# GDN's last three gate outputs, computed in 24 parts inside the first eight entries of the solve's loop

### Which function is being tuned?

```python
def gdn_mixer(xn, w_in, conv_w, a_log, dt_bias, o_gain, w_out):
    qkv, z, a, b = jnp.split(xn @ w_in, [GDN_CONV_DIM, GDN_CONV_DIM + GDN_WIDTH, GDN_CONV_DIM + GDN_WIDTH + hv], axis=-1)
    qkv = jax.nn.silu(causal_conv(qkv, conv_w))
    q, k, v = jnp.split(qkv, [hq * d, 2 * hq * d], axis=-1)
    q = jnp.repeat(l2_norm(q.reshape(bsz, s, hq, d)), rep, axis=2) * d ** -0.5
    k = jnp.repeat(l2_norm(k.reshape(bsz, s, hq, d)), rep, axis=2)
    ...
    tri = jnp.where(strict, jnp.einsum('bhnld,bhnmd->bhnlm', kb, kc) * decay, 0.0) + jnp.eye(L, dtype=f32)
    u = lax.linalg.triangular_solve(tri, vb, left_side=True, lower=True)
    w = lax.linalg.triangular_solve(tri, kb * jnp.exp(gc)[..., None], left_side=True, lower=True)
    ...
    _, o_inter = lax.scan(step, state0, xs)
    o = rms_norm(from_chunks(o_inter), o_gain)
    return (o * jax.nn.silu(z)) @ w_out
```

### What does the change do?

The six halves of gate outputs 5, 6 and 7 are taken out from between the spreads and the transposes. They become 24 parts, one contraction tile (three matmuls) each, and the first eight entries of the loop issue three each on TensorE, after the entry's own matmuls. ScalarE copies these three outputs out of their banks without Silu in the loop, at entries 3, 5 and 8, and applies one Silu over all three at turn 5 of the last tile's second group. The spreads use four banks in turn, not two. The weights and the transposed input now stay in place during the first entries: the solve's tiles and key rows move to other places, most of them laid out at 64 columns a head, not 128, and TensorE waits at the start of token tile 1 until the gates are taken. A wait ahead of the high parts of the next weights is gone.

```diff
--- before.py
+++ after.py
@@ -102,6 +102,10 @@
                 turn = n - tt * TILE_TURNS - g * (TILE_TURNS // 2)
                 if 0 <= turn <= SQUARE_TURNS[-1]:
                     yield tt, g, turn
+
+
+GATE_PARTS = [(c, odd, k) for c in (5, 6, 7) for odd in range(2) for k in range(HALF)]
+PARTS_A_TIME = 3
 
 
 def lane(tt, g):
@@ -321,13 +325,17 @@
         def heads(name, offset_kb):
             return sb(name, offset_kb, [P, GDN_V, P])
 
-        key_rows = sb("key_rows", 64, [P, TT, GDN_QK * P])
-        wq = [sb(f"w_and_queries_{m}", (80, 112)[m], [P, GDN_V, 4, CHUNK]) for m in range(2)]
-        k_dec = [heads(f"keys_decayed_{m}", 88 + 4 * m) for m in range(2)]
-        qk_dec = [heads(f"scores_decayed_{m}", 120 + 4 * m) for m in range(2)]
-        solve_tiles = [[heads(f"{n}_{parity}", at + 4 * m) for m, n in enumerate(
-            ("cross_blocks", "inverse_transposed", "solve_1", "solve_2", "solve_3", "solve_4"))]
-            for parity, at in enumerate((16, 160))]
+        def narrow(name, offset_kb):
+
+            return sb(name, offset_kb, [P, GDN_V, CHUNK])
+
+        key_rows = sb("key_rows", 174, [P, TT, GDN_QK * P])
+        wq = [sb(f"w_and_queries_{m}", (112, 80)[m], [P, GDN_V, 4, CHUNK]) for m in range(2)]
+        k_dec = [heads(f"keys_decayed_{m}", (124, 92)[m]) for m in range(2)]
+        qk_dec = [narrow(f"scores_decayed_{m}", 120 + 2 * m) for m in range(2)]
+        solve_tiles = [[(heads if n == "solve_3" else narrow)(f"{n}_{parity}", at + offset) for n, offset in (
+            ("cross_blocks", 0), ("inverse_transposed", 2), ("solve_1", 4), ("solve_2", 6), ("solve_3", 8), ("solve_4", 12))]
+            for parity, at in enumerate((160, 64))]
         delta_state = heads("delta_state", 184)
         v_new = heads("values_new", 188)
         u_rows = buf_c[:].rearrange("p (t c) (a n) -> p t (c a) n", t=TT, n=P)
@@ -827,10 +835,10 @@
                                         stop=kt == KT - 1 and v is xt_lo)
                 ins.then_inc(small_full, 1)
 
-            def piece(pair, b, odd, dst, rows):
-
-
-                for k in range(HALF):
+            def piece(pair, b, odd, dst, rows, only=None):
+
+
+                for k in range(HALF) if only is None else (only,):
                     if b == 0:
                         pe.wait_ge(w_split, 8 * pair + 4 * odd + k + 1)
                     kt = HALF * odd + k
@@ -839,6 +847,8 @@
                     else:
                         sides = [v[:, odd, k, b * P:b * P + P] for v in (w_hi, w_lo)], [v[:, kt] for v in (xt_hi, xt_lo)]
                     ins = three(dst[:], *sides, kt == 0, kt == KT - 1)
+                if k < HALF - 1:
+                    return
                 if b == 3:
                     ins.then_inc(w_used[odd], 1)
                 elif odd:
@@ -1263,12 +1273,10 @@
                         gate_piece(4, odd)
                     pe.wait_ge(rows_r, st["norms"] + 1)
                     for n in range(8):
-                        if n >= 2:
-                            pe.wait_ge(gdn["qk_ready"], n - 1)
-                        pe.matmul(bank[4 + n % 2][:], selector[0:8, n], scratch(st)["reciprocals"][0:8], start=True, stop=True)\
+                        if n >= 4:
+                            pe.wait_ge(gdn["qk_ready"], n - 3)
+                        pe.matmul(bank[4 + n % 4][:], selector[0:8, n], scratch(st)["reciprocals"][0:8], start=True, stop=True)\
                             .then_inc(gdn["spread"], 1)
-                        if n % 2:
-                            gate_piece(5 + n // 4, n // 2 % 2)
                     pe.wait_ge(gdn["qk_ready"], 8)
 
                     def turn_values(n):
@@ -1282,8 +1290,6 @@
 
                     for n in range(4):
                         turn_values(n)
-                        if n % 2:
-                            gate_piece(7, n // 2)
                     for tt in range(TT):
                         if tt >= 2:
                             pe.wait_ge(gdn["keys_rows"], tt - 1)
@@ -1435,7 +1441,10 @@
                                             stop=i == 3, skip_group_check=True)
                         ins.then_inc(recur["out_full"][g], 1)
 
+                    parts = list(GATE_PARTS)
                     for tt, g, turn in staggered():
+                        if (tt, turn) == (1, 0):
+                            pe.wait_ge(gdn["z_taken"], KT)
                         if turn == 0:
                             build(tt, g)
                         if turn == 1:
@@ -1445,6 +1454,11 @@
                         if turn in RECURRENCE_TURNS:
                             part = RECURRENCE_TURNS.index(turn)
                             (write_state if part % 2 else read_state)(2 * tt + part // 2, g)
+                        for c, odd, k in parts[:PARTS_A_TIME]:
+                            if odd == k == 0:
+                                pe.wait_ge(gdn["z_taken"], c - 1)
+                            piece(st["pair"] + c // 4, c % 4, odd, bank[2 + c % 2], False, k)
+                        parts = parts[PARTS_A_TIME:]
                     for h in range(4):
                         turn_out(h, st["gated"])
 
@@ -1931,9 +1945,8 @@
                     square_tiles(st, [buf_a[:, n] for n in range(2, 8)], base=2)
                     weights_high(st["pair"] + 1, 1)
                     inverse_root(st, 0, 8)
-                    for n in range(3, 7):
+                    for n in (3, 4):
                         take_gate(n)
-                    take_gate(7)
                     for tt in range(TT):
                         act.wait_ge(gdn["keys_full"], tt + 1)
                         act.activation(key_rows[:, tt], bank[6 + tt % 2][:], ACT.Copy).then_inc(gdn["keys_rows"], 1)
@@ -1990,7 +2003,9 @@
                         link(act.activation(y, u, ACT.Ln))
                         act.activation(y, y, ACT.Exp, scale=-0.5).then_inc(gdn["out_roots"], 1)
 
-                    for tt, g, turn in staggered():
+                    finished = [c for c, odd, k in GATE_PARTS for _ in range(odd == 1 and k == HALF - 1)]
+                    at_entry = [-(-GATE_PARTS.index((c, 1, HALF - 1)) // PARTS_A_TIME) for c in finished]
+                    for entry, (tt, g, turn) in enumerate(staggered()):
                         if turn == 0:
                             decays(tt, g)
                         if turn - BUILD_TURNS + 1 in ACT_STEPS:
@@ -1999,9 +2014,14 @@
                             take_out(2 * tt + RECURRENCE_TURNS.index(turn) // 2, g)
                         if turn in SQUARE_TURNS:
                             square_out(tt, g, SQUARE_TURNS.index(turn))
+                        if entry in at_entry:
+                            c = finished[at_entry.index(entry)]
+                            wait_bank(act, st, c // 4, c % 4)
+                            act.activation(buf_d[:, c], bank[2 + c % 2][:], ACT.Copy).then_inc(gdn["z_taken"], 1)
+                        if (tt, g, turn) == (TT - 1, 1, BUILD_TURNS):
+                            act.wait_ge(gdn["z_taken"], KT)
+                            act.activation(buf_d[:, 5:8], buf_d[:, 5:8], ACT.Silu).then_inc(gdn["z_taken"], 1)
                         if (tt, g) == (2, 1) and turn in (TURNS, TURNS + 2):
-                            for early in range(2):
-                                act.wait_ge(solve["full"][lane(2, early)], 2 * n_full)
                             weights_high(st["pair"] + 2, (turn - TURNS) // 2)
                         if (tt, g, turn) == (TT - 1, 1, BUILD_TURNS + 13):
                             out_root(0)
@@ -2643,7 +2663,7 @@
                     for n in range(8):
                         dve.wait_ge(gdn["spread"], n + 1)
                         dve.scalar_tensor_tensor(buf_a[:, n], buf_a[:, n], float(P) ** -.5 if n < GDN_QK else 1.0,
-                                                 bank[4 + n % 2][:], ALU.mult, ALU.mult).then_inc(gdn["qk_ready"], 1)
+                                                 bank[4 + n % 4][:], ALU.mult, ALU.mult).then_inc(gdn["qk_ready"], 1)
                     for n in range(2 * TT):
                         tt, g = divmod(n, 2)
                         dve.wait_ge(gdn["values_full"], n + 1)
@@ -2805,7 +2825,7 @@
                             if turn == RECURRENCE_TURNS[3]:
                                 out_factors(1)
                                 out_normalise(3, 0, 4)
-                    dve.wait_ge(gdn["z_taken"], KT)
+                    dve.wait_ge(gdn["z_taken"], KT + 1)
                     gate(0)
                     gate(1)
                     out_mean(2)
```

### What did one profiled run look like?

The page is one execution under the profiler, slowest core; times in us unless marked ns, Lnnn a source line. Parts: engine busy times, 40 slices in busy tenths (PEclk is TensorE's granted clock), DMA queues, the critical chain, the costliest instruction groups (busy, mean ns, idle before and its releaser), DMA issues.

```text
span 2565.0 us, 33155 instructions
## 1 busy us (share of the span) xinstructions
PE 2386.3 (93%) x13304; PEld 1926.6 (75%) x13304; DVE 1001.1 (39%) x1804; ACT 883.3 (34%) x1356; POOL 930.5 (36%) x706
## 2 busy tenths in 40 slices
PE   5999999989998979999999968899999999999997
PEld 4877777768767867877786647788888788788885
DVE  4534245235526644634215863411102254322204
ACT  3334434233433443334323443422223313322311
POOL 3323343133410013432333312444454454445552
PEclk9999999999998979999999989999999999999998
DMA  4332222032300003332222201233242223232231
GB/s 124 83 66 66 76 83 82 33 79 66 99 33 2 3 34 75 82 82 36 90 82 66 66 33 50 82 99 98 82 132 83 83 97 100 83 98 92 94 112 64
DMA packets 136737, 191.79 MB, mean 75 GB/s; under 512 B 30993, under 2 KB 84625, under 8 KB 136609
## 3 DMA queue, kind: packets, MB, share of 16 engines
q1 hardware_dynamic: 109056, 182.47, 23.7%
q10 hardware_dynamic: 27552, 7.48, 1.4%
HBM read 187.84 MB, written 2.10 MB: 74 GB/s over the span
## 4 chain that ended last, share of the span: by engine, by line
issue 64%; POOL 31%; PE 4%; DVE 1%; DMA 0%; POOLq 0%; ACT 0%; SPq 0%; ACTq 0%
POOL weights_low L628 31%; PE bank L652 1%; PE bank L654 1%; PE bank L653 1%; DMA weights_raw<-in_fox_w_in_dram 0%; POOLq L633 0%; DVE row_statistics L2165 0%; DVE x L2189 0%; DVE x L2191 0%; DVE x L2215 0%; POOLq L626 0%; ACT weights_high L1486 0%; SPq L521 0%; ACT L1486 0%; DVE row_statistics L2182 0%
## 5 line engine op out<-in xcount | busy, mean ns | idle before, releaser
L628 POOL TENSOR_TENSOR weights_low<-weights_raw,weights_high 128x512 fp32r<-128x512 f32 x688 | 927.8, 1381 | 1600.4 <-ACT weights_high L1486 1600.4
L652 PE MATMUL bank<-xt_high,weights_high 128*128 128x512 f32 (+1 forms) x1600 | 616.6, 385 | 30.8 <-POOL weights_low L628 20.4
L654 PE MATMUL bank<-xt_high,weights_low 128*128 128x512 f32 (+1 forms) x1600 | 602.9, 377 | 0.0
L653 PE MATMUL bank<-xt_low,weights_high 128*128 128x512 f32 (+1 forms) x1600 | 602.4, 377 | 0.0
L1486 ACT ACTIVATE weights_high<-weights_raw 128x2048 fp32r<-128x2048 f32 x172 | 329.0, 1914 | 679.6 <-PE bank L654 669.6
L652 PEld LDWEIGHTS bank<-xt_high,weights_high 128*128 128x128 f32 x1600 | 306.3, 191 | 108.3 <-POOL weights_low L628 35.1
L654 PEld LDWEIGHTS bank<-xt_high,weights_low 128*128 128x128 f32 x1600 | 305.9, 191 | 55.4
L653 PEld LDWEIGHTS bank<-xt_low,weights_high 128*128 128x128 f32 x1600 | 306.5, 192 | 50.0
L652 PE MATMUL bank<-weights_high,xt_high 128*128 128x512 f32 x512 | 206.0, 402 | 6.0 <-DVE xt_low L2202 2.8
L654 PE MATMUL bank<-weights_high,xt_low 128*128 128x512 f32 x512 | 200.4, 391 | 0.0
L653 PE MATMUL bank<-weights_low,xt_high 128*128 128x512 f32 x512 | 199.6, 390 | 0.0
(11 more groups left out here) (386 smaller groups left out, 2973.0 us busy)
## 6 DMA issues: line engine op xcount, KB each, us to landing
weights_raw<-in_fox_w_in_dram SPq DMA_DIRECT2D x64, 512.0 KB, 5.7
weights_raw<-in_ffn_w_gate_dram SPq DMA_DIRECT2D x44, 512.0 KB, 4.0
weights_raw<-in_ffn_w_up_dram SPq DMA_DIRECT2D x44, 512.0 KB, 4.9
weights_raw<-in_ffn_w_down_dram SPq DMA_DIRECT2D x40, 512.0 KB, 4.3
weights_raw<-in_gla_w_in_dram SPq DMA_DIRECT2D x24, 512.0 KB, 4.2
weights_raw<-in_gdn_w_in_dram SPq DMA_DIRECT2D x24, 512.0 KB, 4.5
weights_raw<-in_attn_w_qkv_dram SPq DMA_DIRECT2D x24, 512.0 KB, 4.5
weights_raw<-in_conv_w_in_dram SPq DMA_DIRECT2D x24, 512.0 KB, 4.4
```

The costliest lines, as they stand in the source:

```text
L628: pool.tensor_tensor(w_lo[:, odd, k], raw[:, odd, k], w_hi[:, odd, k].bitcast(F32), ALU.subtract)\
L652: pe.matmul(out_ap, lh, rh, start=first, stop=False)
L653: pe.matmul(out_ap, lh, rl, start=False, stop=False)
L654: return pe.matmul(out_ap, ll, rh, start=False, stop=last)
```

### What were the times without the change?

| | before |
|---|---|
| median of 3 runs | 2559.45 us |
| lowest, highest | 2558.5, 2567.01 us |
| the profiled execution's own time | 2566.89 us |
| its span | 2565.0 us |
| mean granted TensorE clock | 0.971 |
| TensorE matmul busy | 2386.3 us (93%) |
| VectorE busy | 1001.1 us (39%) |
| ScalarE busy | 883.3 us (34%) |
| GpSimd busy | 930.5 us (36%) |

### What was expected?

TensorE was taken as the limit up to the loop, a chain of short TensorE, VectorE and ScalarE steps at its start. 15 - 9 + 4 - 1 gave 9 to 10 us less: 2549.5 us, between 2542 and 2558.

### Did it help?

The edit hardly moved the run time (-0.23%).

| | before | changed |
|---|---|---|
| median | 2562.69 us (20 runs) | 2556.97 us (20 runs) |
| lowest to highest | 2558.5 to 2567.39 us | 2551.2 to 2563.43 us |
| ratio to before, 95% interval | | 0.9977, 0.9970 to 0.9984 |
| the profiled execution's span | 2565.0 us | 2557.2 us |
| mean granted TensorE clock | 0.971 | 0.974 |

The kernel became 0.23% faster, 5.7 us by the medians. The forecast was about 10 us. The changed kernel's profiled span is 7.8 us shorter; 6.9 us of that lie in the ledger, and the rest where the change alters nothing.

The account below looks back on a forecast made before the run.

Parts of the forecast that it names:

- The loop should start about 15 us earlier.: Ahead of the loop: six half outputs filling about 18 us leave, so the loop starts about 15 us earlier.
- the spell ahead of the loop: Ahead of the loop: the low-clock spell after the wait for the reciprocals now falls on spreads, costing 1.5 us.
- The transposes: Ahead of the loop: VectorE's copies of 0.69 us limit the value transposes, costing 1.5 us.
- 9 us of delay.: In the loop's first entries: the moved matmuls, 16.4 us in all, partly outlast the waits and delay it by 9 us.
- Entry 0's parts fit in the first gap: At loop entry 0: its parts fit in the 2.28 us of idle time ahead of the products.
- The parts of entries 1 to 4: Ahead of the loop's first step: these parts, 8.2 us, outlast the 2.35 us gap by 5.9 us.
- those of entries 5 to 7: In the loop: the parts of these entries add about 1 us each past their waits.
- Should run at the full one, worth 4 us.: In the loop: the steps until 790 us, at 0.50 of the clock before, run at full clock, gaining 4 us.
- The late Silu, 1 us, and the copies that hide.: On ScalarE: three copies of 0.6 us hide; the late wide Silu with one more table load costs about 1 us.
- The rival named beforehand: Thinner stretch ahead of the loop lowers the clock; parts take 0.427 us a matmul, 31 us; end near 2564 us; no own chance.

### Why was the prediction wrong in size and right in direction?

The forecast was 10 us less, by four terms: 15 us won ahead of the loop, 9 us given back in it, 4 us won by the clock, 1 us for a late Silu. Measured are 5.7 us by the medians (ratio 0.9977, interval 0.9970 to 0.9984). The times below are TensorE's, each from one profiled execution: from the first row spread to the start of the solve's loop, from there to the step of turn 7, from there to the second token tile, and from there to the join, the output product's first matmul with the low part of the gated rows.

**The main cause of the gain.** The moved matmuls cost about half as much in their new place as in their old one. With 66 of the 72 left out, the time up to the join is 13.3 us below the kernel before and only 6.4 us below the changed one (11.0 and 5.1 us timed, the latter uncertain by some 4 us). In the new place they fill waits that were 2.28 and 2.35 us long, and they keep the clock at 1.00 where it was 0.50. The new layout has no part in it: with it kept and the halves put back ahead of the loop the ratio was 1.0001 (0.9992 to 1.0009). The four banks were tested only in that order, with halves between the spreads. Nor will any place in the loop do: all 24 parts in one block at its first entry made the kernel 0.21% slower than before.

**The step that failed: "The loop should start about 15 us earlier."** It starts 12.0 us earlier, counted from the first spread (20.7 us for 32.7 us). The term that was too small is the lower clock on what is left behind. I had let the spell ahead of the loop last as it did before, 3.4 us, and only fall on the spreads, for 1.5 us. It lasted 13.7 us. From the first spread to the first transpose the changed kernel takes 12.8 us; before, without the halves between, it was 7.6 us. That is 5.2 us more, not 1.5. The transposes take 1.8 us more, for 1.5 forecast, and the six halves had filled 19.0 us, not 18: 19.0 - 5.2 - 1.8 = 12.0. With the two halves of one output put back among the spreads, TensorE was at 1.2 GHz for 6.8 us in all ahead of the loop, its last four spreads took 3.70 us at full clock (eight took 12.02 us in the changed kernel), and the loop started only 3.1 us later although 5.5 us of matmuls had come back. The Trainium skill, in "TensorE: Matmul & The Clock Gate", section "What's actually happening", says that the throttled state is the default and that activity releases it. This trace shows TensorE busy 9.22 of 10 us in just that stretch, at a granted clock of 0.53, so here the busy time of its records did not go with a release.

**"9 us of delay."** It was 10.7 us (23.0 us for 12.3 us from the loop's start to turn 7). "Entry 0's parts fit in the first gap" missed: six of their nine matmuls ran at 0.427 us, not 0.228, in a spell of 3.4 us, and the products came 1.2 us later. The parts of entries 1 to 4 then added 5.9 us, as forecast, and those of entries 5 to 7 added 3.6 us, not 3.

**"Should run at the full one, worth 4 us."** Right: from turn 7 to the second token tile 9.4 us for 13.3 us. But another spell of 3.4 us, at 790 us, took 0.9 us back a little later, and this term I had not foreseen.

**The late Silu, 1 us, and the copies that hide.** Right: the three copies take 0.6 us each and no engine waits for them. Around the Silu, TensorE waits 1.27 us for ScalarE where it waited 0.15 us; counted from the first spread, the loop is 4.4 us ahead of the kernel before up to there and 3.3 us ahead behind it.

These make 12.0 - 10.7 + 4.0 - 0.9 - 1.1 = 3.3 us. The profiled execution won 3.6 us more in the recurrence's tail, where the low spell lasted 10.2 us and not 20.5 us: 6.9 us to the join, and 5.7 us by the medians. The tail came at another time and in the new layout; with the layout alone changed it had its 20.5 us again. For the forecast this gain was luck: I had no term for it, and without it the forecast would have been three times too large by this profile.

The forecast time of 2549.5 us also started from a median of three runs, 2559.45 us, which lies 3.2 us below that of twenty, 2562.69 us. That the measured 2556.97 us lies within the stated 2542 to 2558 us owes something to this as well.

**The rival named beforehand**, that the thinner stretch lowers the clock and the parts run at 0.427 us a matmul throughout, was the true mechanism ahead of the loop but reached only six matmuls of the first parts. The chances put 0.66 on a gain over 0.3%; it was 0.23%.

**What stays open.** I also spread the parts over the entries two or four at a time, not three. Two an entry is 2.1 us better than three to the join in its profile, four an entry 1.0 us worse, and both time like three within intervals of about 2.3 us on either side. Low spells outside this stage fall differently in each execution: from the join to the end the profiled executions took 1610.3 to 1614.5 us, and the first spread stands between 729.1 and 733.7 us, though none of the kernels changes anything there. That is as large as the differences asked about, so the timings can't settle them. Why the tail's low spell was shorter in every kernel with the parts in the loop than with the halves ahead of it (6.8 to 17.1 us for 20.5 us) is not shown either. Nor is the loss of all parts in one block, 5.4 us timed against 1.8 us in its profile.

### What carries over to other kernels?

Price a moved piece of TensorE work at both places with the clock of each: what is left behind may run at the lower clock, as here, where taking some 19 us of matmuls out from among small spreads and transposes brought only 12.0 us. Fill a chain's waits step by step, not in one block: the block filled one wait, and the steps behind it fell back to the low clock.

### What did the runs show of the hardware?

TensorE can be all but fully busy in the records and stay at 1.2 GHz: 9.22 of 10 us at 0.53 with spreads of 8 rows in the changed kernel, 10.00 of 10 us at 1.00 with parts of 128 rows among the solve's steps (two parts an entry). The Trainium skill, in "Trainium Kernel Development and Optimization", section "Performance Expectations", calls matmul busy time a bad metric for how close a kernel is to roofline, since matmuls are pipelined; this stretch agrees with the warning, and here the clock is a further reason. The spell with the spreads alone was 13.7 us long in each of the five profiled executions that had them alone, and its first stretch was 3.4 us long in the three that had gate halves among them.
